# The branch for further overflow chunks moves from behind the last expert pass to between passes 13 and 14

### What is the reference?

```python
h = modulate(rmsnorm(x, norm2_g), sh2, sc2)
y = zeros_like(t)
for e in range(32):                       # top-1 group, top-2 experts in it
    a, u = split(t @ w_up[e], 2)
    y = y + combine[:, e:e+1] * ((silu(a) * u) @ w_down[e])
x = x + g2 * y
return rmsnorm(x, final_g)
```

### What was edited?

The passes are split into two groups. Pass 13 is the last one of the first segment: it does not transpose and multiply for pass 14, does not gather for pass 16 and loads no weights; these four things come first in the second segment. Before the segment ends, VectorE writes into the first pair of `yb` (which waits for the scatter of pass 12), and GpSimd waits for pass 13 and for all scatters up to it. The general part takes the weight and gather buffers that pass 13 used. The final norm no longer stands behind a barrier and a test.

```diff
-        st_T(0); st_up(0)
-        for s in range(NS):
-            if s + 1 < NS:
-                st_T(s + 1)
-            st_down(s)
-            gather(s + 3)
-            for j in range(NB, NS):
-                if (j - NB) * 30 // (NS - 1 - NB) == s:
-                    wload(j, [("pass", s)])
-            if s + 1 < NS:
-                st_up(s + 1)
-            scatter(s)
-
-        S.seg = 1
+        PB0 = 13
+        RS, RG = PB0 % NB, PB0 % NG
         gsem = [...]
         def rest():
...
-    out=wx[0], ... out=xg[0][h], ... wup_v(0) ... wdn_v(0)
+    out=wx[RS], ... out=xg[RG][h], ... wup_v(RS) ... wdn_v(RS)
...
+        st_T(0); st_up(0)
+
+        def passes(lo, hi, behind):
+            for s in range(lo, hi):
+                last = s == hi - 1 and behind
+                if s + 1 < NS and not last:
+                    st_T(s + 1)
+                st_down(s)
+                if not last:
+                    more(s)
+                    if s + 1 < NS:
+                        st_up(s + 1)
+                scatter(s)
+
+        def more(s):
+            gather(s + (4 if NG == 4 else 3))
+            for j in range(NB, NS):
+                if (j - NB) * 30 // (NS - 1 - NB) == s:
+                    wload(j, [("pass", s)])
+
+        passes(0, PB0 + 1, True)
+        for h in range(2):
+            MS(yb[0][h][:, 0:1], 0.0)
+        S.op("pool", lambda e: e.memset(stat[:, 106:107], 0.0), [("accw", q, h) for q in range(PB0 + 1) for h in range(2)] + [("pass", PB0)], [stat[:, 106:107]])
+        S.seg = 1
+        more(PB0)
+        st_T(PB0 + 1); st_up(PB0 + 1)
+        passes(PB0 + 1, NS, False)
```

More of the change, by code:

```diff
@@ L1144, in rest @@
                     c = j * 3
-                    up(g.indirect_dma_start(out=wx[0], out_offset=None, in_=wmoe_d, in_offset=bass.IndirectOffsetOnAxis(ap=ovt[:, c:c + 1], axis=0),
+                    up(g.indirect_dma_start(out=wx[RS], out_offset=None, in_=wmoe_d, in_offset=bass.IndirectOffsetOnAxis(ap=ovt[:, c:c + 1], axis=0),
                                             bounds_check=bnd(NE * 128 - 1), oob_is_err=False), q0, 16)
@@ L1156, in rest @@
                     for h, q in ((0, q1), (1, q2)):
-                        up(g.indirect_dma_start(out=xg[0][h], out_offset=None, in_=h2_d,
+                        up(g.indirect_dma_start(out=xg[RG][h], out_offset=None, in_=h2_d,
                                                 in_offset=bass.IndirectOffsetOnAxis(ap=lov[:, 2 * h:2 * h + 1], axis=0),
@@ L1162, in rest @@
                         for k in range(8):
-                            ins = nc.tensor.transpose(psb[TB[h]][:, k * 128:(k + 1) * 128], xg[0][h][:, k * 128:(k + 1) * 128], identb[:])
+                            ins = nc.tensor.transpose(psb[TB[h]][:, k * 128:(k + 1) * 128], xg[RG][h][:, k * 128:(k + 1) * 128], identb[:])
                         up(ins, sp_)
@@ L1174, in rest @@
                             for k in range(8):
-                                ins = nc.tensor.matmul(ps[UB[q]][:, jj * 256:(jj + 1) * 256], lhsT=wup_v(0)[:, k, c0:c0 + 128], rhs=xgT[0][:, k, :], start=k == 0, stop=k == 7)
+                                ins = nc.tensor.matmul(ps[UB[q]][:, jj * 256:(jj + 1) * 256], lhsT=wup_v(RS)[:, k, c0:c0 + 128], rhs=xgT[0][:, k, :], start=k == 0, stop=k == 7)
                     up(ins, sp_)
@@ L1185, in rest @@
                             for f in range(2):
-                                ins = nc.tensor.matmul(ps[DB[2 * h + n_]][:], lhsT=actT[0][:, f, h * 128:(h + 1) * 128], rhs=wdn_v(0)[:, f, n_ * 512:(n_ + 1) * 512], start=f == 0, stop=f == 1)
+                                ins = nc.tensor.matmul(ps[DB[2 * h + n_]][:], lhsT=actT[0][:, f, h * 128:(h + 1) * 128], rhs=wdn_v(RS)[:, f, n_ * 512:(n_ + 1) * 512], start=f == 0, stop=f == 1)
                     up(ins, sp_)
```

### What does the profiler show before the change?

How to read it: one execution, slowest core, us unless ns; L and a number is a source line. 1 busy time by engine, 2 the same in 40 slices (tenths; PEclk the granted TensorE clock), 3 DMA queues, 4 the chain that set the end, 5 groups by cost and what they waited for, 6 DMA issues and landing times. The chain is left out here.

```text
span 1096.0 us, 15933 instructions; the slowest of 8 cores (1079.7 to 1096.0 us)
## 1 busy us (share of the span) xinstructions
PE 715.3 (65%) x4967; PEld 421.1 (38%) x5048; DVE 544.3 (50%) x1047; ACT 399.2 (36%) x719; POOL 332.3 (30%) x309
## 2 busy tenths in 40 slices
PE   0149973789999998098979711764765585577500
PEld 0146431334455554034434311543544363455300
DVE  0165861354688888063544562443453364345443
ACT  0383220230666663019558621221222131222162
POOL 2030000000455552000002534364634485555400
PEclk9969996889999999599999955887978898889855
DMA  9999999999899999999947296989978989989579
GB/s 133 291 228 178 113 128 135 134 157 125 102 106 111 124 105 181 209 160 178 179 168 162 89 167 195 290 170 193 201 175 174 208 142 228 196 178 223 94 260 356
DMA packets 73562, 190.23 MB, mean 174 GB/s; under 512 B 15480, under 2 KB 15864, under 8 KB 69120
## 3 DMA queue, kind: packets, MB, share of 16 engines
q0 software_dynamic: 39536, 100.67, 65.4%
q1 hardware_dynamic: 33664, 88.41, 25.0%
q10 hardware_dynamic: 272, 0.07, 0.0%
HBM read 241.89 MB, written 91.78 MB: 304 GB/s over the span
## 5 line engine op out<-in xcount | busy, mean ns | idle before, releaser
L326 PE MATMUL ps<-s_B 128*128 128x512 bf16 (+3 forms) x3664 | 626.5, 331 | 58.8 <-DMA s_B<-win 31.2
L326 PEld LDWEIGHTS ps<-s_B 128*128 128x128 bf16 (+1 forms) x3744 | 340.8, 100 | 330.5 <-issue 123.1
L319 ACT ACTIVATE s_B<-ps 128x512 bf16<-128x512 f32 (+4 forms) x350 | 182.7, 577 | 378.1 <-PE ps L326 333.7
L334 PE MATMUL ps<-s_identb,s_B 128*128 128x128 bf16 x816 | 72.0, 255 | 171.8 <-DMA s_B<-h_rows,s_slst 109.1
L288 DVE TENSOR_TENSOR s_B<-ps,s_B 128x512 f32<-128x512 f32 (+2 forms) x156 | 101.7, 670 | 108.1 <-PE ps L326 88.9
L297 DVE SCALAR_TENSOR_TENSOR s_B<-ps,s_slst,s_B 128x512 f32<-128x512 f32 x128 | 88.2, 746 | 107.8 <-DMA acc_rows<-s_B,s_slst 96.0
L319 ACT ACTIVATE s_B<-ps,s_B,s_A 128x256 bf16<-128x256 bf16 (+1 forms) x156 | 78.6, 584 | 171.5 <-PE ps L334 161.7
L1064 POOL DMA_INDIRECT acc_rows<-s_B,s_slst x64 | 102.6, 1602 | 116.4 <-DVE s_B L297 74.2
L334 PEld LDWEIGHTS ps<-s_identb,s_B 128*128 128x128 bf16 x816 | 63.0, 116 | 182.1 <-issue 179.8
L891 POOL DMA_INDIRECT slot_list<-s_pay,s_posi x32 | 32.0, 999 | 200.1 <-DVE s_posi L303 146.8
L288 POOL TENSOR_TENSOR s_B<-s_B,s_m 128x512 bf16<-128x512 bf16 x60 | 67.9, 1150 | 69.3 <-ACT s_B L319 69.3
(11 more groups left out here) (75 smaller groups left out, 298.8 us busy)
## 6 DMA issues: line engine op xcount, KB each, us to landing
w_cast<-wmoe POOLq DMA_DIRECT2D x22, 1536.0 KB, 37.6
s_B<-w_cast SPq DMA_DIRECT2D x22, 1536.0 KB, 26.6
s_B<-x SPq DMA_DIRECT2D x32, 512.0 KB, 19.8
s_B<-wmoe POOLq DMA_DIRECT2D x10, 1536.0 KB, 16.0
s_B<-wada POOLq DMA_DIRECT2D x12, 1024.0 KB, 30.7
s_B<-win POOLq DMA_DIRECT2D x8, 1024.0 KB, 38.3
acc_rows<-s_B SPq DMA_DIRECT2D x16, 512.0 KB, 12.7
s_B<-acc_rows SPq DMA_DIRECT2D x16, 512.0 KB, 11.6
```

The lines of the kernel that those rows point to most:

```text
L319: S.op("act", lambda e: e.activation(out=out, in_=a, func=func, **kw), aps(a, scale, bias), aps(out, accum))
L326: ins = e.matmul(o, lhsT=l, rhs=r, start=s0, stop=s1)
L334: ins = e.transpose(o, i_, identb[:])
```

### How long did it take before?

| | |
|---|---|
| time, median of three runs | 1104.97 us |
| the profiled execution's own time | 1097.52 us |
| its span (slowest core, core 6) | 1096.0 us |
| spans of the eight cores | 1079.7 to 1096.0 us |
| TensorE matmul busy | 715.3 us (65%) |
| VectorE busy | 544.3 us (50%) |
| ScalarE busy | 399.2 us (36%) |
| GpSimd busy | 332.3 us (30%) |
| software DMA queue (gather, scatter, casting loads) | 65.4% of 16 engines |
| hardware DMA queue (SyncE's loads and stores) | 25.0% of 16 engines |

### What was expected?

The passes were taken as bound by the DMA engines and the latency of scatters and gathers behind weight loads. 12 to 13 us lost, less 5.5 gained, made about 7 us slower: 1112 us, range 1101 to 1124.

### What happened to the run time?

Slower: a run takes 1.5% more time than it did.

The kernel takes 1118.2 us after the change (median of 14 runs), against 1104.43 us before (14 runs): ratio 1.0151, with a 95% interval of 1.0119 to 1.0183. It is slower by about 16.7 us (1.51% of 1104.43 us), where 7 us were forecast; the time lies inside the stated range. The ratio leaves out the runs in which the cores of one die had a lower clock, so it is not the quotient of the two medians.

A forecast was written before the change was run, and what follows sets the result against it.

The forecast's parts named there:

- barrier and test about 5.5 us: At the kernel's end, 10.4 us from last scatter to first norm load less 4.7 landing; same price taken between passes 13 and 14.
- the landing and the refill: Between passes 13 and 14: scatter lands in 4.7 to 11.6 us; pipeline refills in some 14 us up to pass 14's scatter.
- the landing times: Scatters were taken to land in 4.7 to 11.6 us; the shortest, 4.7 us, stays before the final norm.
- the gain at the end: Before the final norm, the barrier and test beyond the scatter's landing go, saving about 5.5 us, all on the path.
- what is won back: In the passes after the pause: of 17 us delay at pass 14's scatter, 12 to 13 us stay lost.
- the DMA engines' idle time: From pass 13's landing to the restart they stand nearly idle, some 15 us, with 0.14 of 190 us free later.
- The rival, that the whole pause is won back: Passes after the barrier run at TensorE's pace; only the 5.5 us gain is left, 1099.5 us; no separate chance given.
- The chances: For the whole kernel: 0.14 faster by over 0.5%, 0.30 within 0.5%, 0.56 slower by over 0.5%.

### Why was the prediction wrong?

**The main cause.** The end of the segment (the barrier of all engines, then the test of the count and the jump over the general part) was priced too low between the passes: 5.5 us were forecast, and it cost 18.5. The move makes the scatter of pass 14 come 28.1 us later, where 17 were forecast (59.7 against 31.6 us from the scatter of pass 11, mean of eight cores). A ladder of runs splits this:

| what is in place between passes 13 and 14 | scatter of pass 11 to that of 14, us | last wait to the up matmuls of pass 14, us | ratio to before |
|---|---|---|---|
| nothing, one segment | 31.8 | - | 0.9953 |
| the drain: wait for all scatters, pass 14 not begun | 41.9 | 3.95 | 1.0013 |
| drain and barrier | 50.8 | 13.1 | 1.0059 |
| drain, barrier, test, general part of one chunk | 51.6 | 14.1 | 1.0072 |
| drain, barrier, test, general part of thirteen chunks (the change) | 60.4 | 21.1 | 1.0151 |

("The drain" is here the wait for the scatters; DRAIN in capitals is an instruction of an engine's queue. The first row's stretch is of four cores; the stretch in the last row is from a second trace of the changed kernel.) Of these 60.4 us, 10 us over the first row are the drain, 8.9 us the barrier, and 9.6 us the test with its jump, 8.8 of them the jump: 18.5 us for the segment's end. Nearly all of the barrier's share is GpSimd's DRAIN, the instruction in which its queue stands at the barrier: 7.99 us on every core with all its scatters landed. Where the barrier stands alone, about 0.9 us more is a table that ScalarE loads again behind it. The jump's share is TensorE's: its branch took 3.9 us (the slowest core), and then its transposes stopped half-way for some 4 us; with twelve of the thirteen chunks of code taken out, the branch took 0.36 us and the stop was gone, while SyncE started 9.1 us behind the last wait in both. The Trainium skill's page "Runtime: NRT & Kernel Launch", section "Instruction fetch mechanics", says that a taken branch to a target outside the window of instructions that is held forces a fetch by DMA before the engine can go on; the 3945 against 358 ns agree with it, though no run here shows the fetch itself.

**The step that failed: "barrier and test about 5.5 us".** It was got at the end of the kernel before, as the 10.4 us from the last scatter to the first load of the final norm less 4.7 us for the landing of the scatter, as though barrier and test came behind the landing. The landing and the barrier ran side by side. There GpSimd's DRAIN took 11.28 us on the profiled core, from 1033.0 to 1044.3 us, and the DMA engines moved nothing from 1040 us on: the landing was over inside it. The subtraction gives what is saved where the barrier goes away, since the landing stays; it does not give the price of a barrier that starts only when all has landed, which is 9.1 us to SyncE's first instruction. And it was read from SyncE alone. At the end of the kernel TensorE's branch also took 4.5 us, but TensorE had nothing left to do; between the passes VectorE waits for what TensorE makes and GpSimd's scatter for VectorE, and TensorE's up matmuls start 21.1 us behind the last landing, against 3.95 without the segment's end.

**Right: the landing and the refill.** The forecast had the scatter of pass 13 land within 4.7 to 11.6 us, about 7 in its sum, and the pipeline refilled in some 14 us up to the scatter of pass 14. Measured were 8.3 us for the landing, and 14.0 us for the refill in the run with the wait but without barrier and test. In the changed kernel 31.5 us pass from the landing to that scatter, and the 17.5 us between the two stand where 5.5 were forecast.

**Right by luck: the landing times.** The line with 4.7 and 11.6 us was taken for the scatters', and it is that of the 16 loads of the final norm alone. The 4.7 us happen to lie near what holds for the scatters at the end: with no segment's end the first load starts 5.8 us behind the issue of the last scatter (core 6).

**Right: the gain at the end.** Forecast 5.5 us. From the last scatter to the end the time fell from 62.2 to 56.9 us, 5.3 us; with no segment's end anywhere the kernel ran at 0.9953 (0.9911 to 0.9996), about 5 us.

**Right in kind, wrong in size: what is won back.** The forecast was that 17 us of delay would shrink to 12 or 13. Of 28.1 us some 8 were won back, all by pass 20 (57.6 to 49.6 us from pass 14 to 20); from there on the two kernels ran alike (117.2 and 117.6). What is won back did not grow with the pause: these passes took 49.6 to 50.6 us in every run with a pause, with the drain alone (10 us) as with the whole change (28 us). So the drain was nearly won back, and the segment's end was not. Why these passes stop at some 50 us is not shown. The net of the traces, 28.1 - 8.1 + 0.4 - 5.3 = 15.1 us, stands against 16.7 us by the ratio.

**Right in kind: the DMA engines' idle time is what is lost.** Forecast were some 15 us in which they stand nearly idle. From the landing to the first load of weights, 9.1 us on the slowest core, they moved nothing. From the scatter of pass 11 to the last one they were busy for 184.4 us before and 183.9 after, and idle for 22.0 and 42.9 us (mean of eight cores): the 20.4 us of delay at the last scatter are idle time of the DMA engines. They also had less to give than the 0.14 that the forecast took for free: that share takes in the wait behind the last scatter, and from the scatter of pass 14 to the last one they were already busy 0.90 of the time.

**The rival, that the whole pause is won back,** fell: 20 us of delay were left at the last scatter.

**The chances** put slower by over 0.5% first, at 0.56, and it came. The size was off since the pause was.

### What carries over to other kernels?

A gap at the end of a stage shows what overlapped there, not what each part costs when it stands alone: take the queue's own rows (DRAIN, the branch of each engine) before moving a barrier, and look at the engine that will have to start behind it, not at the one that happened to start behind it before. See also whose landing a line tells: a tile's line can hold loads and leave out the scatters. A general part that never runs can still cost: here the code of twelve of its thirteen chunks cost 8.8 us of the stretch for being jumped over. A short body kept them off the path, and so did the place behind the last work of TensorE. A wait on semaphores alone was much cheaper than the segment's end: TensorE and SyncE went on 0.3 us behind it and GpSimd 0.8, against 8.4 to 9.0 us with the barrier and 9.1 to about 13 us with barrier, test and jump.

### What did the hardware show that was not expected?

- GpSimd's DRAIN at the barrier takes 7986 or 7987 ns on all eight cores when every scatter had landed; where it begins with scatters still in flight it takes 10.6 to 13.3 us between the passes and 9.8 to 12.8 us at the end of the kernel before. VectorE's took 107 ns at the changed kernel's barrier. What GpSimd does in these 8 us is not shown.
- The same test's branch costs 50 to 72 ns on ScalarE, GpSimd, SyncE and VectorE and 3.4 to 5.4 us on TensorE, and 0.35 us there when the jump is short. For four of the engines this is below the 108 ns that the Trainium skill's page "Advanced Engine Details and Errata", section "Control Flow Timing", gives for a compare-and-branch; for TensorE the trace is far above it. Why TensorE alone pays for the jump is not shown.
- Behind the barrier ScalarE loads its activation table again (1.28 us), with or without a test; with the drain alone it does not. In the stretch without work, 844 to 861 us, TensorE's granted clock stood at 0.50 of full speed (1.2 GHz), and its first 32 up matmuls behind the pause took 5.6 us where they took 3.65 at full clock (2.4 GHz). This is hardly a part of the segment's price: with the drain alone, behind a pause of 21 us on core 0, they took 5.0 to 6.4 us on the eight cores.
